# Rope key tables computed in the transpose phase instead of in the rope key phase

## The chip, the cores and the metric

The kernel runs on the 8 NeuronCores of one Trainium2 chip, the same program on each. Two cores share a batch element; each core computes 1024 of its 2048 positions. The metric is the device time in microseconds (us) of the slowest core, from the first to the last instruction and what lies around them; lower is better.

## The reference, cut to what matters

One layer of a transformer-like block over x (4, 2048, 2048): RMSNorm, an input projection, two attentions, an output projection, a gated FFN with a short convolution. The change touches the rotary part of the shared key:

```python
def rope_tables(positions):
    half = MLA_ROPE_DIM // 2                      # 32
    inv_freq = ROPE_THETA ** (-jnp.arange(half) / half)
    ang = positions[..., None] * inv_freq
    return jnp.cos(ang), jnp.sin(ang)

def apply_rope(x, cos, sin):
    x1, x2 = jnp.split(x, 2, axis=-1)
    return jnp.concatenate([x1 * cos - x2 * sin, x1 * sin + x2 * cos], axis=-1)

h = rmsnorm(x, g_attn_pre)
proj = h @ w_in        # columns: q | k | v | q-latent | kv-latent | k_rope (64)
k_rope = apply_rope(k_rope, cos, sin)
```

## The kernel before

The program is straight-line code in phases, parted by `P.barrier()`: every engine waits there until all others and all transfers are done. Each `P.op` waits, by semaphores, for the last writer of what it reads and for the last writer and readers of what it writes, on its own engine too (TensorE excepted). Each engine executes its instructions in program order; so does each queue that issues transfers (SP's and POOL's).

**Phase A1, transposes (lines 319 to 399).** Activations arrive as 25 blocks of 128 positions in seven groups: four groups of four blocks of the whole context ("c"), two of four of the core's own positions ("o"), one block of halo ("h"). `a1_stage1(gi)` does, block by block: load to `xa` (issued on SP, into one of four buffers), sum of squares on ScalarE (line 357, `junkA`), reciprocal root by Ln and Exp on ScalarE (308, 309), scaling to bfloat16 on VectorE (line 360, `xbt`). `a1_stage2(gi)` transposes the group's 16 column blocks k on TensorE (line 374) into PSUM bank k % 8 and copies each out, even k on ScalarE (line 390), odd k on VectorE (line 392), to `xT_ctx` or `xT_own`. The order of the program is stage1(0), then for each gi: stage1(gi+1), stage2(gi). So on each engine the copies of group gi stand behind the norm work of group gi+1 and ahead of that of group gi+2, and the transposes of k = 8 to 15 need banks that the copies of k = 0 to 7 free.

**Phase A2, rope key (lines 404 to 463).** POOL issues three loads of the 64 rope columns of `w_in` (`wkr`, and `wkrs` in two halves with the rotation's halves exchanged), one behind the other on one channel. Then, for each of four pieces n of 512 positions: `make_tables` loads the positions to 64 partitions (SP), computes on VectorE the angle (lines 422, 423) and twice, for the cosine and for the sine, its reduction to the range of Sin (lines 427 to 435: nine operations), each followed by a Sin on ScalarE (line 436), and a sign for the sine (438). All share one buffer record `B_tab`, so each operation waits for the one ahead. TensorE makes the two projections of the piece in PSUM banks 6 and 7 (line 456, 16 matmuls each); VectorE multiplies them by the tables and adds (lines 460 to 462, `krT`). A barrier ends it. Then POOL issues the first `stg` load, and the projections of k, v and the latents follow (line 516 on). `make_tables` is used a second time, for the queries, ahead of the second attention.

Of the kernel before, what the change touches and what calls it, by code (L numbers as in the profile page):

```python
# [27 lines left out]
GCQ, GCKV, GOSB, GOMLA, GFP, CB, CW0, CW1, CW2, INVF, SGN, NG = 0, 4, 6, 14, 22, 38, 126, 214, 302, 390, 391, 392  # L28
# [184 lines left out]
def build_program(stop=None):  # L213
    nc = bass.Bass("TRN2", target_bir_lowering=False)
    P = Prog(nc)
# [15 lines left out]
    pos_ctx = din("pos_ctx", [1, S], I32)  # L231
# [21 lines left out]
    gp = A("gp_s", [128, NG], F32)  # L253
# [4 lines left out]
    B_const = Buf()  # L258
# [13 lines left out]
    PB = [Buf(excl=True) for _ in range(8)]  # L272
# [4 lines left out]
    def PS(i, lo, hi, p0=0, p1=128):  # L277
        return PST(i)[p0:p1, i % 4, lo:hi]
# [26 lines left out]
    AR = Arena(nc, lo, nc.sbuf_top)  # L305
# [5 lines left out]
    def dump(name, ap_sb, shape, rd):  # L311
# [23 lines left out]
    chg = P.chan("gb")  # L335
    P.dma("sp", gpre_b[:], bass.AP(grow, 0, [[0, 128], [1, D]]), [], [B_gb], chg)
    B_ss = [Buf() for _ in range(64)]
    groups = [("c", g) for g in range(4)] + [("o", g) for g in range(2)] + [("h", 0)]
    blkc = [0]
    evc = [0]  # L340

    def a1_stage1(gi):
        kind, g = groups[gi]
        nb = 1 if kind == "h" else 4
        for i in range(nb):
            xi = i
            bi_ = 4 * (gi % 2) + i
            blk = blkc[0]
            blkc[0] += 1
            if kind == "c":  # L350
                src = x_ctx.ap()[(4 * g + i) * 128:(4 * g + i + 1) * 128, :]
            elif kind == "o":
                src = x_own.ap()[(4 * g + i) * 128:(4 * g + i + 1) * 128, :]
            else:
                src = x_halo.ap()
            P.dma("sp", xa[xi][:], src, [], [B_xa[xi]], ch_xa[xi])
            P.op("act", lambda e: e.activation(junkA[:], xa[xi][:], AF.Square, accum_out=ssA[:, blk:blk + 1]),
                 [B_xa[xi]], [B_junk, B_ss[blk]])
            rsqrt_ops(rsA[:, blk:blk + 1], ssA[:, blk:blk + 1], 1.0 / D, [B_ss[blk]], [B_ss[blk]])
            P.op("dve", lambda e: e.scalar_tensor_tensor(xbt[bi_][:], xa[xi][:], rsA[:, blk:blk + 1], gpre_b[:], ALU.mult, ALU.mult),  # L360
                 [B_xa[xi], B_ss[blk], B_gb], [B_xb[bi_]])

    def a1_stage2(gi):
        kind, g = groups[gi]
        nb = 1 if kind == "h" else 4
        xs_ = [xbt[4 * (gi % 2) + i] for i in range(nb)]
        Bx = [B_xb[4 * (gi % 2) + i] for i in range(nb)]
        for k in range(16):
            bi = k % 8

            def tr(e):
                r = None
                for i in range(nb):
                    r = e.transpose(PSB(bi)[:, i * 128:(i + 1) * 128], xs_[i][:, k * 128:(k + 1) * 128], cbf[:, IDB, :])
                return r
            P.op("pe", tr, Bx + [B_const], [PB[bi]])
            eng = "act" if evc[0] % 2 == 0 else "dve"
            evc[0] += 1
            if kind == "c":
                o_ap, i_ap, wr = xT_ctx[:, k, g * 512:(g + 1) * 512], PSB(bi)[:, 0:512], [B_xTc[k][g]]  # L380
            elif kind == "o":
                o_ap = xT_own[:, k, 2 * g:2 * g + 2, 2:CH]
                i_ap = PSB(bi)[:, 0:512].rearrange("p (a b) -> p a b", b=256)
                wr = [B_xTo[k][2 * g], B_xTo[k][2 * g + 1]]
            else:
                o_ap = xT_own[:, k, :, 0:2]
                i_ap = PSB(bi)[:, 0:128].rearrange("p (s j) -> p s j", j=32)[:, :, 0:2]
                wr = [B_xTo[k][s] for s in range(4)]
            if eng == "act":
                P.op("act", lambda e: e.activation(o_ap, i_ap, AF.Copy), [PB[bi]], wr)  # L390
            else:
                P.op("dve", lambda e: e.tensor_copy(o_ap, i_ap), [PB[bi]], wr)

    a1_stage1(0)
    for gi in range(len(groups)):
        if gi + 1 < len(groups):
            a1_stage1(gi + 1)
        a1_stage2(gi)
    P.barrier()
    AR.release("xa0", "xa1", "xa2", "xa3", "xbt0", "xbt1", "xbt2", "xbt3", "xbt4", "xbt5", "xbt6", "xbt7", "junkA", "gpre_b")  # L400

    if stop_here("A1"):
# [5 lines left out]
    krT = AR.alloc("krT", [64, S], BF16)  # L408
    B_big = Buf()
    wkr = AR.alloc("wkr", [128, 16, 64], BF16)  # L410
    wkrs = AR.alloc("wkrs", [128, 16, 64], BF16)
# [4 lines left out]
    P.dma("pool", wkrs[:, :, 0:32], w_in_v[:, :, 3872:3904], [], [B_wkr], ch_wkr)  # L416
    P.dma("pool", wkrs[:, :, 32:64], w_in_v[:, :, 3840:3872], [], [B_wkr], ch_wkr)

    def make_tables(pos_ap_bcast, ncols, CC, SS, tmpf, tmpi, B_t, chp):
        posi, ang, a2, tf = tmpi, tmpf[0], tmpf[1], tmpf[2]  # L420
        P.dma("sp", posi[:, 0:ncols], pos_ap_bcast, [], [B_t], chp)
        P.op("dve", lambda e: e.tensor_copy(ang[:, 0:ncols], posi[:, 0:ncols]), [B_t], [B_t])
        P.op("dve", lambda e: e.tensor_scalar(ang[:, 0:ncols], ang[:, 0:ncols], gp[0:64, INVF:INVF + 1], None, ALU.mult),
             [B_t, B_const], [B_t])
        for shift, dst, sg in ((PI / 2, CC, False), (0.0, SS, True)):
            a2v, tfv, tiv = a2[:, 0:ncols], tf[:, 0:ncols], posi[:, 0:ncols]
            P.op("dve", lambda e: e.tensor_scalar(a2v, ang[:, 0:ncols], shift, None, ALU.add), [B_t], [B_t])
            P.op("dve", lambda e: e.tensor_scalar(tfv, a2v, 1.0 / (2 * PI), None, ALU.mult), [B_t], [B_t])
            P.op("dve", lambda e: e.tensor_copy(tiv, tfv), [B_t], [B_t])
            P.op("dve", lambda e: e.tensor_copy(tfv, tiv), [B_t], [B_t])  # L430
            P.op("dve", lambda e: e.scalar_tensor_tensor(a2v, tfv, -2 * PI, a2v, ALU.mult, ALU.add), [B_t], [B_t])
            P.op("dve", lambda e: e.tensor_single_scalar(tfv, a2v, PI, ALU.is_gt), [B_t], [B_t])
            P.op("dve", lambda e: e.scalar_tensor_tensor(a2v, tfv, -2 * PI, a2v, ALU.mult, ALU.add), [B_t], [B_t])
            P.op("dve", lambda e: e.tensor_single_scalar(tfv, a2v, -PI, ALU.is_lt), [B_t], [B_t])
            P.op("dve", lambda e: e.scalar_tensor_tensor(a2v, tfv, 2 * PI, a2v, ALU.mult, ALU.add), [B_t], [B_t])
            P.op("act", lambda e: e.activation(dst, a2v, AF.Sin), [B_t], [B_t])
            if sg:
                P.op("dve", lambda e: e.tensor_scalar(dst, dst, gp[0:64, SGN:SGN + 1], None, ALU.mult), [B_t, B_const], [B_t])

    tmpf = [AR.alloc(f"tbf{i}", [64, 512], F32) for i in range(3)]  # L440
    tmpi = AR.alloc("tbi", [64, 512], I32)
    CCc = AR.alloc("CCc", [64, 512], F32)
    SSc = AR.alloc("SSc", [64, 512], F32)
    t1k = AR.alloc("t1k", [64, 512], F32)
    t2k = AR.alloc("t2k", [64, 512], F32)
    B_tab = Buf()
    B_t12 = Buf()
    chp = P.chan("pos")
    for n in range(4):
        make_tables(bass.AP(pos_ctx, n * 512, [[0, 64], [1, 512]]), 512, CCc[:], SSc[:], tmpf, tmpi, B_tab, chp)  # L450
        b1, b2 = 6, 7
        for bb, wsel in ((b1, wkr), (b2, wkrs)):
            def mm(e):
                r = None
                for k in range(16):
                    r = e.matmul(PS(bb, 0, 512, 0, 64), wsel[:, k, :], xT_ctx[:, k, n * 512:(n + 1) * 512],
                                 start=(k == 0), stop=(k == 15))
                return r
            P.op("pe", mm, [B_wkr] + [B_xTc[k][n] for k in range(16)], [PB[bb]])
        P.op("dve", lambda e: e.tensor_tensor(t1k[:], PS(b1, 0, 512, 0, 64), CCc[:], ALU.mult), [PB[b1], B_tab], [B_t12])  # L460
        P.op("dve", lambda e: e.tensor_tensor(t2k[:], PS(b2, 0, 512, 0, 64), SSc[:], ALU.mult), [PB[b2], B_tab], [B_t12])
        P.op("dve", lambda e: e.tensor_tensor(krT[:, n * 512:(n + 1) * 512], t1k[:], t2k[:], ALU.add), [B_t12], [B_big])
    P.barrier()
    AR.release("wkr", "wkrs", "tbf0", "tbf1", "tbf2", "tbi", "CCc", "SSc", "t1k", "t2k")
    stg = [AR.alloc(f"stg{i}", [128, 16, 256], BF16) for i in range(2)]
    B_stg = [Buf() for _ in range(2)]
    ch_stg = [P.chan(f"stg{i}") for i in range(2)]
# [256 lines left out]
    for t in range(nst + 7):  # L724
        if t < nst:
            h, s, kb, c = steps[t]
# [19 lines left out]
    tmpi = AR.alloc("toi", [64, 4 * CHP], I32)  # L746
# [553 lines left out]
```

How the kernel before makes its waits and increments, by code:

```python
    def _wait_need(self, e, need):  # L72
        seen = self.seen[e]
        for sem, val in need.items():
            if seen.get(sem, 0) >= val:
                continue
            self.eng[e].wait_ge(sem, val)
            seen[sem] = val
            self.nwaits += 1
# [48 lines left out]
    def op(self, e, fn, reads=(), writes=()):  # L128
        self._collect(e, reads, writes)
        ins = fn(self.eng[e])
        self.cnt[e] += 1
        tok = (self.sem[e], self.cnt[e])
        ins.then_inc(self.sem[e], 1)
        self._record(tok, reads, writes)
        self.nops += 1
        return tok
# [1 line left out]
    def dma(self, q, out, in_, reads, writes, chan):  # L138
        self._collect(q, reads, writes, extra=(chan.last,))
        ins = self.eng[q].dma_start(out=out, in_=in_)
        chan.count += 1
        tok = (chan.sem, 16 * chan.count)
        ins.then_inc(chan.sem, 16)
        chan.last = tok
        self._record(tok, reads, writes)
        self.nops += 1
        return tok
```

## Time and profile before

| | us |
|---|---|
| time, median of 2 runs (2720.73 to 2721.01) | 2720.87 |
| time of the profiled execution | 2723.46 |
| its span on the slowest core (core 7) | 2722.4 |
| spans of the 8 cores | 2693.8 to 2722.4 |
| TensorE busy with matmuls, core 7 | 2260.3 (83%) |
| VectorE busy | 957.3 (35%) |
| ScalarE busy | 878.6 (32%) |

All rows below are of the slowest core. Times of day in them are us from the start of its span. PE is TensorE's matmuls, PEld its weight loads, DVE VectorE, ACT ScalarE, POOL and SP the two engines that issue transfers; L392 is line 392 of the kernel. In square brackets stands how long the engine had been idle before an instruction, and what released it.

### The profile page before, as it was taken

What the parts mean: (1) busy time and instruction counts of PE and PEld (TensorE: products, weight loads), DVE (VectorE), ACT (ScalarE), POOL (GpSimd) and SP (SyncE); (2) the same over time, 40 slices, a digit from 0 to 9 for tenths busy, and PEclk for the clock granted to TensorE, in tenths of its full rate; (3) what the DMA queues carried; (4) which work ended last, traced back from release to release, by engine and by line L of the source; (5) the groups of instructions that cost most, each with busy time, mean ns of one, the idle gap of its engine ahead of it and who ended that gap; (6) DMA issues with size and microseconds to landing.
All of it is one profiled execution on the core that took longest, in us unless ns stands there. A gap on an engine that the chain in (4) does not pass through costs nothing.

```text
span 2722.4 us, 44604 instructions; the slowest of 8 cores (2693.8 to 2722.4 us)
## 1 busy us (share of the span) xinstructions
PE 2260.3 (83%) x16598; PEld 1575.0 (58%) x16598; DVE 957.3 (35%) x1573; ACT 878.6 (32%) x1825; POOL 195.8 (7%) x185
## 2 busy tenths in 40 slices
PE   1446999679899992999993887999999999999962
PEld 1422487444444441445441445888888887888852
DVE  4662111135555564212116343444444443000032
ACT  5700011236556671444454232222222221111110
POOL 0000000000000000000000000111111111111100
PEclk9668999889999996989895998999999999999975
DMA  7513232130010002110007634887878786777725
GB/s 236 174 14 47 32 47 32 16 51 9 9 17 1 1 2 35 13 13 7 7 1 124 170 124 55 79 78 73 78 76 77 72 78 61 70 75 75 73 56 205
DMA packets 344883, 167.68 MB, mean 62 GB/s; under 512 B 309280, under 2 KB 334240, under 8 KB 336608
## 3 DMA queue, kind: packets, MB, share of 16 engines
q0 software_dynamic: 334624, 97.00, 35.7%
q1 hardware_dynamic: 10048, 67.82, 7.4%
q8 instruction: 138, 2.26, 0.4%
q14 instruction: 73, 0.60, 0.1%
HBM read 245.02 MB, written 16.78 MB: 96 GB/s over the span
## 4 chain that ended last, share of the span: by engine, by line
PE 76%; DVE 8%; DMA 7%; ACT 4%; issue 4%; DVEq 0%; SPq 0%; ACTq 0%; POOL 0%; POOLq 0%
PE psA L1099 11%; PE psB L1099 11%; PE psA L1157 10%; PE psA L1010 5%; PE psB L300 5%; PE psB L711 3%; PE psA L874 2%; PE psB L644 2%; PE psA L516 2%; PE psB L528 2%; PE psA L528 2%; PE psB L516 2%; PE psB L691 2%; PE psA L893 2%; PE psA L873 2%
## 5 line engine op out<-in xcount | busy, mean ns | idle before, releaser
L1157 PE MATMUL psA<-G,wd 128*128 128x256 bf16 x2816 | 317.0, 274 | 7.8 <-DVE G L1112 5.8
L1099 PE MATMUL psA<-h2T,wu 128*128 128x258 bf16 x2816 | 318.9, 274 | 4.4 <-DVE A L1107 2.9
L1099 PE MATMUL psB<-h2T,wu 128*128 128x258 bf16 x2816 | 316.9, 273 | 0.0
L1157 PEld LDWEIGHTS psA<-G,wd 128*128 128x128 bf16 x2816 | 276.3, 98 | 42.2 <-issue 9.1
L1099 PEld LDWEIGHTS psA<-h2T,wu 128*128 128x128 bf16 x2816 | 276.4, 98 | 40.1 <-issue 4.9
L1099 PEld LDWEIGHTS psB<-h2T,wu 128*128 128x128 bf16 x2816 | 275.5, 98 | 34.2
L300 PE MATMUL psB<-v_sb,cbf_s 128*128 128x512 bf16 x654 | 194.1, 378 | 3.7 <-DVE qT L647 3.7
L694 DVE CAST chi<-psB 1x258 bf16<-1x258 f32 x288 | 119.5, 415 | 150.6 <-PE psB L711 97.2
L698 ACT ACTIVATE EC<-psB 128x258 f32<-128x258 f32 x320 | 119.4, 381 | 139.6 <-PE psB L688 72.7
L140 POOL DMA_DIRECT2D wu<-w_up x88 | 100.5, 1142 | 723.7 <-DMA wu<-w_up 341.5
L882 ACT ACTIVATE Pm<-psA 128x258 bf16<-128x258 f32 x320 | 116.6, 385 | 101.8 <-PE psA L874 48.9
L1010 PE MATMUL psA<-wo,mixT 128*128 128x512 bf16 x512 | 114.9, 386 | 31.9 <-DVE mixH L964 17.4
L1105 ACT ACTIVATE A<-psB,gp_s 128x1032 f32<-128x1032 f32 x44 | 53.4, 1214 | 258.7 <-PE psB L1099 258.7
L1180 DVE SCALAR_TENSOR_TENSOR y2T<-y2T,gp_s,rbF 128x1024 f32<-128x1024 f32 x16 | 19.2, 1280 | 326.3 <-ACT rbF L309 326.3
L703 DVE TENSOR_TENSOR Am<-EZ,EC 128x258 bf16<-128x258 f32 x320 | 128.1, 406 | 0.4 <-ACT EC L698 0.4
L1107 DVE SCALAR_TENSOR_TENSOR A<-psB,gp_s,A 128x1024 f32<-128x1024 f32 x44 | 56.5, 1284 | 194.9 <-ACT A L1105 185.4
L1105 ACT ACTIVATE A<-psA,gp_s 128x1032 f32<-128x1032 f32 x44 | 53.4, 1214 | 219.7 <-PE psA L1099 219.7
L1160 ACT ACTIVATE y2T<-psA 128x256 f32<-128x256 f32 x64 | 24.6, 385 | 281.5 <-PE psB L1141 204.9
L873 PE MATMUL psA<-qn,kn 128*128 128x258 bf16 x320 | 92.6, 289 | 22.0 <-ACT Pm L882 20.1
L678 ACT ACTIVATE EZ<-psA 128x516 f32<-128x516 f32 x160 | 95.8, 599 | 35.7 <-PE psA L670 35.7
L1107 DVE SCALAR_TENSOR_TENSOR A<-psA,gp_s,A 128x1024 f32<-128x1024 f32 x44 | 56.5, 1284 | 142.2 <-ACT A L1105 138.9
L679 ACT ACTIVATE SP<-EZ 128x516 bf16<-128x516 f32 x160 | 101.7, 636 | 14.7
(206 smaller groups left out, 3238.7 us busy)
## 6 DMA issues: line engine op xcount, KB each, us to landing
wu<-w_up POOLq DMA_DIRECT2D x88, 512.0 KB, 6.9
wd<-w_down POOLq DMA_DIRECT2D x32, 704.0 KB, 9.1
xa<-x_ctx SPq DMA_DIRECT2D x16, 1024.0 KB, 8.6
stg<-w_in POOLq DMA_DIRECT2D x11, 1024.0 KB, 9.4
xa<-x_own SPq DMA_DIRECT2D x8, 1024.0 KB, 7.7
wo<-w_o POOLq DMA_DIRECT2D x4, 2048.0 KB, 34.1
xr<-x_own SPq DMA_DIRECT2D x8, 1024.0 KB, 7.0
x1s<-t SPq DMA_DIRECT2D x8, 1024.0 KB, 4.7
```

The source lines that it names most:

```text
L300: r = e.matmul(PS(7, 0, 512), cbf[:, ONES, :], src_ap, start=True, stop=True)
L516: r = e.matmul(PS(b, 0, 512), st[:, k, m * 128:(m + 1) * 128], xT_ctx[:, k, n * 512:(n + 1) * 512], start=(k == 0), stop=(k == 15))
L528: r = e.matmul(PS(b, 0, 256), xT_ctx[:, k, tb * 128:(tb + 1) * 128], st[:, k, :], start=(k == 0), stop=(k == 15))
L694: P.op("dve", lambda e: e.tensor_copy(chi[:], PS(CBK[z], 0, CH, 0, 1)), [PB[CBK[z]]], [B_car])
L698: P.op("act", lambda e: e.activation(EC[z][:], PS(CBK[z], 0, CH), AF.Exp), [PB[CBK[z]]], [B_EC[z]])
L703: P.op("dve", lambda e: e.tensor_tensor(Am[z][:], EZ[u % 3][:, i % 2, 0:CH], EC[z][:], ALU.mult), [B_EZ[u % 3], B_EC[z]], [B_Am[z]])
L873: e.matmul(PS(SB_[z], 0, CH), kn[hi][:, kb * 128:(kb + 1) * 128], qn[hi][:, s, 0:CH], start=True, stop=False)
L882: P.op("act", lambda e: e.activation(Pm[w][:], PS(SB_[z], 0, CH), AF.Exp, scale=SC_ML), [PB[SB_[z]]], [B_Pm[w]])
L1010: r = e.matmul(PS(n, 0, 512), lhs, wo[:, f, n * 512:(n + 1) * 512], start=(f == 0), stop=(f == 15))
L1099: r = e.matmul(PS(base + s, 0, CH), wu[i][hh][:, k, :], h2T[:, k, s, 0:CH], start=(k == 0), stop=(k == 15))
L1107: P.op("dve", lambda e: e.scalar_tensor_tensor(A1[hh][:], U[:, :, 1:257], gp[:, CW1 + col:CW1 + col + 1], A0[hh][:, :, 2:CH], ALU.mult, AL ...
L1157: r = e.matmul(PS(b, 0, 256), wd[i][:, c, :], G[:, c, s * 256:(s + 1) * 256], start=(c == 0), stop=(c == NCT - 1))
```

## The change

The position loads and the 20 VectorE operations for each of the four pieces go from phase A2 into phase A1: for gi = 0 to 3 they are put between `a1_stage1(gi + 1)` and `a1_stage2(gi)`, writing the reduced angles to two tables `CCf` and `SSf` for all 2048 positions. The eight Sin operations and the four sign operations go to the end of phase A1, ahead of its barrier. All pieces share one buffer record (`_btab`). In phase A2 only the weight loads, the projections and the three VectorE operations per piece remain; the products are written over the tables, so that the buffers `CCc`, `SSc`, `t1k`, `t2k` and one temporary are gone. `make_tables` now does both reductions and then both Sin operations.

```diff
+    def tables_pre(pos_ap_bcast, ncols, CC, SS, tmpf, tmpi, B_t, chp, te):
+        posi, ang, tf = tmpi, tmpf[0], tmpf[1]
+        P.dma("sp", posi[:, 0:ncols], pos_ap_bcast, [], [B_t], chp)
+        P.op(te, lambda e: e.tensor_copy(ang[:, 0:ncols], posi[:, 0:ncols]), [B_t], [B_t])
+        P.op(te, lambda e: e.tensor_scalar(ang[:, 0:ncols], ang[:, 0:ncols], gp[0:64, INVF:INVF + 1], None, ALU.mult),
+             [B_t, B_const], [B_t])
+        def fma(a2v, tfv, c):
+            if te == "dve":
+                P.op(te, lambda e: e.scalar_tensor_tensor(a2v, tfv, c, a2v, ALU.mult, ALU.add), [B_t], [B_t])
...
+        for shift, dst in ((PI / 2, CC), (0.0, SS)):
+            a2v, tfv, tiv = dst, tf[:, 0:ncols], posi[:, 0:ncols]
+            P.op(te, lambda e: e.tensor_scalar(a2v, ang[:, 0:ncols], shift, None, ALU.add), [B_t], [B_t])
+            P.op(te, lambda e: e.tensor_scalar(tfv, a2v, 1.0 / (2 * PI), None, ALU.mult), [B_t], [B_t])
+            P.op(te, lambda e: e.tensor_copy(tiv, tfv), [B_t], [B_t])
+            P.op(te, lambda e: e.tensor_copy(tfv, tiv), [B_t], [B_t])
+            fma(a2v, tfv, -2 * PI)
+            P.op(te, lambda e: e.tensor_single_scalar(tfv, a2v, PI, ALU.is_gt), [B_t], [B_t])
+            fma(a2v, tfv, -2 * PI)
+            P.op(te, lambda e: e.tensor_single_scalar(tfv, a2v, -PI, ALU.is_lt), [B_t], [B_t])
+            fma(a2v, tfv, 2 * PI)
+
+    def tables_sin(CC, SS, B_t, te):
+        P.op("act", lambda e: e.activation(CC, CC, AF.Sin), [B_t], [B_t])
+        P.op("act", lambda e: e.activation(SS, SS, AF.Sin), [B_t], [B_t])
+        P.op(te, lambda e: e.tensor_scalar(SS, SS, gp[0:64, SGN:SGN + 1], None, ALU.mult), [B_t, B_const], [B_t])
+
+    def make_tables(pos_ap_bcast, ncols, CC, SS, tmpf, tmpi, B_t, chp):
+        tables_pre(pos_ap_bcast, ncols, CC, SS, tmpf, tmpi, B_t, chp, "dve")
+        tables_sin(CC, SS, B_t, "dve")
...
+    CCf = AR.alloc("CCf", [64, S], F32, top=True)
+    SSf = AR.alloc("SSf", [64, S], F32, top=True)
+    tmpfA = [AR.alloc(f"tbf{i}", [64, 512], F32) for i in range(2)]
+    tmpiA = AR.alloc("tbi", [64, 512], I32)
+    _btab = Buf()
+    B_tabf = [_btab] * 4
+    chp = P.chan("pos")
+    def tab_pre(n):
+        tables_pre(bass.AP(pos_ctx, n * 512, [[0, 64], [1, 512]]), 512, CCf[:, n * 512:(n + 1) * 512],
+                   SSf[:, n * 512:(n + 1) * 512], tmpfA, tmpiA, B_tabf[n], chp, "dve")
...
         if gi + 1 < len(groups):
             a1_stage1(gi + 1)
+        if gi < 4:
+            tab_pre(gi)
         a1_stage2(gi)
+    for n in range(4):
+        tables_sin(CCf[:, n * 512:(n + 1) * 512], SSf[:, n * 512:(n + 1) * 512], B_tabf[n], "dve")
     P.barrier()
...
     for n in range(4):
-        make_tables(bass.AP(pos_ctx, n * 512, [[0, 64], [1, 512]]), 512, CCc[:], SSc[:], tmpf, tmpi, B_tab, chp)
+        CCc = CCf[:, n * 512:(n + 1) * 512]
+        SSc = SSf[:, n * 512:(n + 1) * 512]
         b1, b2 = 6, 7
...
-        P.op("dve", lambda e: e.tensor_tensor(t1k[:], PS(b1, 0, 512, 0, 64), CCc[:], ALU.mult), [PB[b1], B_tab], [B_t12])
-        P.op("dve", lambda e: e.tensor_tensor(t2k[:], PS(b2, 0, 512, 0, 64), SSc[:], ALU.mult), [PB[b2], B_tab], [B_t12])
-        P.op("dve", lambda e: e.tensor_tensor(krT[:, n * 512:(n + 1) * 512], t1k[:], t2k[:], ALU.add), [B_t12], [B_big])
+        P.op("dve", lambda e: e.tensor_tensor(CCc, PS(b1, 0, 512, 0, 64), CCc, ALU.mult), [PB[b1], B_tab], [B_t12])
+        P.op("dve", lambda e: e.tensor_tensor(SSc, PS(b2, 0, 512, 0, 64), SSc, ALU.mult), [PB[b2], B_tab], [B_t12])
+        P.op("dve", lambda e: e.tensor_tensor(krT[:, n * 512:(n + 1) * 512], CCc, SSc, ALU.add), [B_t12], [B_big])
     P.barrier()
```

## Rows read from the trace of the kernel before

**Rows 1.** The page's chain of work that ended last, shares by engine.

```profile
PE 76%; DVE 8%; DMA 7%; ACT 4%; issue 4%; DVEq 0%; SPq 0%; ACTq 0%; POOL 0%; POOLq 0%
```

**Rows 2.** Stages: window, length, busy us (instructions) by engine, clock, DMA share, GB/s.

```profile
54.60:71.33 16.73, 5.97 (x67) 5.59 (x65) 12.34 (x13) 13.81 (x26) 0.00 (x0) 0.62 0.72 218
132.60:217.20 84.60, 35.40 (x128) 16.11 (x128) 50.48 (x97) 6.33 (x9) 3.56 (x3) 0.69 0.16 13
230.00:342.00 112.00, 111.94 (x514) 50.57 (x515) 11.07 (x16) 8.96 (x15) 3.43 (x3) 0.99 0.28 36
```

**Rows 3.** The chain in one group of phase A1: start, us, what.

```profile
67.45 0.43 DVE xT_ctx L392
...
71.33 2.00 ACT junkA L357 x2
```

**Rows 4.** Timeline of the same group: start, us, engine, line, operation.

```profile
65.19 2.35 DVE L360 SCALAR_TENSOR_TENSOR xbt<-xa,rsA,gpre_b 128x2048 bf16<-128x2048 f32 x1 [0.22 <-ACT rsA L309]
...
67.45 0.75 DVE L392 COPY xT_ctx<-psA 128x512 bf16<-128x512 bf16 x2
68.02 1.44 PE L374 MATMUL psA<-cbf_s,xbt 128*128 128x128 bf16 x12 [1.79 <-DVE xT_ctx L392]
...
69.12 0.60 ACT L390 ACTIVATE xT_ctx<-psA 128x512 bf16<-128x512 bf16 x1 [1.67 <-PE psA L374]
```

**Rows 5.** Timeline, phase A2: the tables of the third piece.

```profile
181.66 0.42 DVE L422 CAST tbf<-tbi 64x512 f32<-64x512 int32 x1 [2.39 <-DMA tbi<-pos_ctx]
...
187.49 0.68 DVE L435 SCALAR_TENSOR_TENSOR tbf<-tbf,tbf 64x512 f32<-64x512 f32 x1
189.00 0.42 DVE L427 TENSOR_SCALAR tbf<-tbf 64x512 f32<-64x512 f32 x1 [0.83 <-ACT CCc L436]
...
193.71 0.68 DVE L435 SCALAR_TENSOR_TENSOR tbf<-tbf,tbf 64x512 f32<-64x512 f32 x1
194.49 0.63 ACT L436 ACTIVATE SSc<-tbf 64x512 f32<-64x512 f32 x1 [5.59 <-DVE tbf L435]
195.23 0.48 DVE L438 TENSOR_SCALAR SSc<-SSc,gp_s 64x512 f32<-64x512 f32 x1 [0.83 <-ACT SSc L436]
195.81 0.68 DVE L460 TENSOR_TENSOR t1k<-psB,CCc 64x512 f32<-64x512 f32 x1
```

**Rows 6.** Timeline: from the end of phase A1 to the first pieces.

```profile
132.20 0.42 DVE L392 COPY xT_own<-psB 128x8 bf16<-128x8 bf16 x2
133.54 1.27 POOL L140 DMA_DIRECT2D wkr<-w_in  x1 [123.13 <-DVE xT_own L392]
143.03 1.28 ACT L436 ACT_TABLE_LOAD   x1 [10.55 <-DVE tbf L435]
144.33 0.63 ACT L436 ACTIVATE CCc<-tbf 64x512 f32<-64x512 f32 x1
148.58 6.41 PE L456 MATMUL psB<-xT_ctx,wkr 128*64 128x512 bf16 x16 [16.30 <-DVE tbf L432]
154.83 3.62 PE L456 MATMUL psB<-xT_ctx,wkrs 128*64 128x512 bf16 x16
158.28 3.62 PE L456 MATMUL psB<-xT_ctx,wkr 128*64 128x512 bf16 x16
158.62 0.68 DVE L461 TENSOR_TENSOR t2k<-psB,SSc 64x512 f32<-64x512 f32 x1 [2.77 <-PE psB L456]
```

**Rows 7.** Timeline: the last operation of the rope key phase.

```profile
216.28 0.68 DVE L462 TENSOR_TENSOR krT<-t1k,t2k 64x512 bf16<-64x512 f32 x1
```

**Rows 8.** Timeline: POOL's issue of a load of `stg`, after the rope key phase.

```profile
259.71 1.14 POOL L140 DMA_DIRECT2D stg<-w_in  x1 [39.81 <-PE psB L516]
```

**Rows 9.** DMA issues to 300 us: engine, count, size, median us to landing.

```profile
wkr<-w_in POOLq DMA_DIRECT2D x1, 256.0 KB, 5.4
wkrs<-w_in POOLq DMA_DIRECT2D x2, 128.0 KB, 4.2
...
hf_s<-hflag SPq DMA_DIRECT2D x1, 4.0 KB, 1.6
```

More of the change, by code:

```diff
@@ L317, in dump @@
         dbg_outs[name] = P.dma("sp", t.ap(), tv, [dbg_buf], [], dbg_ch[0])
+    def tables_pre(pos_ap_bcast, ncols, CC, SS, tmpf, tmpi, B_t, chp, te):
[7 more added lines that the diff above has]
+                P.op(te, lambda e: e.scalar_tensor_tensor(a2v, tfv, c, a2v, ALU.mult, ALU.add), [B_t], [B_t])
+            else:
+                P.op(te, lambda e: e.tensor_scalar(tfv, tfv, c, None, ALU.mult), [B_t], [B_t])
+                P.op(te, lambda e: e.tensor_tensor(a2v, a2v, tfv, ALU.add), [B_t], [B_t])
+        for shift, dst in ((PI / 2, CC), (0.0, SS)):
[16 more added lines that the diff above has]
+        tables_sin(CC, SS, B_t, "dve")
     xT_ctx = AR.alloc("xT_ctx", [128, 16, S], BF16)
@@ L397, in build_program @@
             a1_stage1(gi + 1)
+        if gi < 4:
+            tab_pre(gi)
         a1_stage2(gi)
+    for n in range(4):
+        tables_sin(CCf[:, n * 512:(n + 1) * 512], SSf[:, n * 512:(n + 1) * 512], B_tabf[n], "dve")
     P.barrier()
+    AR.release("tbf0", "tbf1", "tbi")
     AR.release("xa0", "xa1", "xa2", "xa3", "xbt0", "xbt1", "xbt2", "xbt3", "xbt4", "xbt5", "xbt6", "xbt7", "junkA", "gpre_b")
@@ L417, in build_program @@
     P.dma("pool", wkrs[:, :, 32:64], w_in_v[:, :, 3840:3872], [], [B_wkr], ch_wkr)
[L419 to L445, printed above, removed]
     B_tab = Buf()
     B_t12 = Buf()
-    chp = P.chan("pos")
     for n in range(4):
-        make_tables(bass.AP(pos_ctx, n * 512, [[0, 64], [1, 512]]), 512, CCc[:], SSc[:], tmpf, tmpi, B_tab, chp)
+        CCc = CCf[:, n * 512:(n + 1) * 512]
@@ L459, in build_program @@
             P.op("pe", mm, [B_wkr] + [B_xTc[k][n] for k in range(16)], [PB[bb]])
-        P.op("dve", lambda e: e.tensor_tensor(t1k[:], PS(b1, 0, 512, 0, 64), CCc[:], ALU.mult), [PB[b1], B_tab], [B_t12])
-        P.op("dve", lambda e: e.tensor_tensor(t2k[:], PS(b2, 0, 512, 0, 64), SSc[:], ALU.mult), [PB[b2], B_tab], [B_t12])
-        P.op("dve", lambda e: e.tensor_tensor(krT[:, n * 512:(n + 1) * 512], t1k[:], t2k[:], ALU.add), [B_t12], [B_big])
+        P.op("dve", lambda e: e.tensor_tensor(CCc, PS(b1, 0, 512, 0, 64), CCc, ALU.mult), [PB[b1], B_tab], [B_t12])
+        P.op("dve", lambda e: e.tensor_tensor(SSc, PS(b2, 0, 512, 0, 64), SSc, ALU.mult), [PB[b2], B_tab], [B_t12])
+        P.op("dve", lambda e: e.tensor_tensor(krT[:, n * 512:(n + 1) * 512], CCc, SSc, ALU.add), [B_t12], [B_big])
     P.barrier()
-    AR.release("wkr", "wkrs", "tbf0", "tbf1", "tbf2", "tbi", "CCc", "SSc", "t1k", "t2k")
+    AR.release("wkr", "wkrs", "CCf", "SSf")
     stg = [AR.alloc(f"stg{i}", [128, 16, 256], BF16) for i in range(2)]
```

## The prediction

> **What bounds the kernel now.** I read the page first. TensorE carries three quarters of the chain that ended last [rows 1], but that is a mean over phases; the change touches only the first 217 us, so I cut these into stages. In phase A1 neither TensorE nor VectorE is full: a steady group of four blocks takes 16.73 us, with TensorE busy 6.0, VectorE 12.3 and ScalarE 13.8 [rows 2]. VectorE is idle 4.4 us of it, so it looks as if it had room. The rope key stage, 84.6 us long, has TensorE busy 35.4 and VectorE 50.5 [rows 2]: there VectorE's tables keep TensorE waiting. Next, the chain of waits within one A1 group, to see who sets the 16.73 us. It runs from VectorE's copy at 67.45 over the transposes behind it to ScalarE's first square of the next group at 71.33 [rows 3]. The timeline shows how: the scaling of the fourth block ends on VectorE at 67.54 (65.19 + 2.35), the copies of the odd banks begin in that moment, TensorE has waited 1.79 us for them, and ScalarE 1.67 us for TensorE [rows 4]. So VectorE, though not full, is on the path between its last scaling and its first copy; there is no gap in that place. Its idle time lies elsewhere, where it waits for ScalarE.
>
> **What goes in: phase A1.** `tab_pre(gi)` stands just in that place: behind the scalings of group gi+1, ahead of the odd copies of group gi. Its price comes from the third piece, on which nothing disturbs VectorE [rows 5]. The conversion, the frequency and the first reduction run from 181.66 to the end of line 435 (187.49 + 0.68 = 188.17): 6.51 us. The second reduction runs from 189.00 to 193.71 + 0.68 = 194.39: 5.39 us. Between two dependent operations lies 0.10 us (195.23 + 0.48 to 195.81), here twice. Together 12.1 us for 20 operations. Queued behind them on VectorE are the eight odd copies; for the first of these waits TensorE's k = 9, whose bank is not free, behind that in TensorE's order k = 10, and for this ScalarE's sixth copy, behind which stand the squares of the next group but one. ScalarE can copy k = 0 to 8 meanwhile, but it does this already in the shadow of the last scaling and then waits [rows 4]. So all 12.1 us go into the group's time, four times: **+48.4 us**.
>
> The four position loads cost nothing, for these reasons. On SP each stands behind the block loads of group gi+1; the first is issued right behind the last of these, which must land, be squared (2.0 us [rows 3]) and be scaled (2.35 us [rows 4]) before VectorE comes to the tables; at the same delay it has over 4 us to spare. The later ones wait on SP for the tables ahead, and the next block loads queue behind them; but these need buffers that VectorE frees only after those tables and the copies behind them, so SP is not the later. If that cover were gone, VectorE would wait for a load as it did in the old phase A2, 2.39 us a piece [rows 5].
>
> **What goes in: the Sin tail.** Behind the last copies, with nothing else left in the phase, come one table load, 143.03 to 144.33 = 1.30 us [rows 6], and four times: Sin 0.73, Sin and the way to VectorE 0.74 (194.49 to 195.23), sign and the way back 0.58 (195.23 to 195.81) [rows 5]; the pieces are serial because they share one record. 1.30 + 4 x 2.05 = 9.5. ScalarE is done 0.1 us ahead of VectorE there: **+9.4 us**.
>
> The rows put Sin directly behind the load. The Trainium skill ("ScalarE: Activation LUTs", section "What ACT_TABLE_LOAD costs") counts 1.28 us for the load and a drain, 2.66 us in all, which speaks a little against the change; by it the sum would be 1.4 us higher, but the load in this trace shows no such drain, and I keep 1.30.
>
> **What comes out: the rope key stage.** It lasts from the end of A1 at 132.62 (132.20 + 0.42) to 216.28 + 0.68 = 216.96 [rows 6, 7]: 84.3 us. What remains is this. The three weight loads follow on the barrier, one behind the other; the first matmul stands at 148.58, 16.0 us after the barrier [rows 6]. In the kernel before, the tables of the first piece ran beside that wait; now nothing does, so it stands bare in full. Then eight sets of 16 matmuls, back to back: VectorE's work per piece is three operations of about 0.8 us each, less than the 6.9 us of two sets, and it frees one bank while TensorE fills the other. The first set begins at the lower of the clock's two levels (1.2 against 2.4 GHz) and takes 6.25 us (148.58 to 154.83); the ones behind it without a gap start 3.45 us apart (154.83 to 158.28) [rows 6]. 6.25 + 7 x 3.45 = 30.4. The tail: the product follows a set's end by 0.34 us (154.83 + 3.45 to 158.62), then 0.79 to the sum and 0.68 for it: 1.8. New stage: 16.0 + 30.4 + 1.8 = 48.2; **-36.1 us**.
>
> Here a page sees a further gain. The Trainium skill ("SBUF — State Buffer", section "SBUF: two separate sides") says that VectorE's fast single-source operations lock GpSimd, which writes the descriptors of its own queue, out of a shared port, and gives 3.1 us for a 0.62 us transfer. By that page, as an estimate, three loads could save 3 x 2.5 = 7.5 us once VectorE is still. The trace does not show such a stretch in POOL's own issues: 1.27 us for the first weight load [rows 6], 1.14 for a larger one at a quiet VectorE later [rows 8]. I put the gain at nothing and keep it as a rival.
>
> **What is unchanged.** The first `stg` load still waits for the barrier. TensorE is idle ahead of it in either kernel, so the k projections start at the lower clock as they did. The later `make_tables` has the same operations in another order: both reductions, then both Sin; no cover and no wait changes, 0 (at most 0.2 us gained). Buffers dropped and others at the top of the memory cost nothing: they are address choices.
>
> **The sum.** 48.4 + 9.4 - 36.1 = +21.7 us. The work was moved from a place where 16 us of it lay beside the weight loads, to one where none of it lies beside anything. On the profiled execution's own time that is 2723.46 + 21.7 = 2745.2; the median lies 2.6 us below that execution, so 2720.87 + 21.7 = 2742.6. I take 2742.
>
> **Bounds of what the trace does not show.** The tables on VectorE under A1's DMA load (share 0.72; in the old place they ran at 0.16 [rows 2]): the 14 single-source operations of a set take 0.42, the two-source ones 0.68 [rows 5]; at worst all take 0.68: 4 x 14 x 0.26 = +14.6. At best nothing. I take nothing: no row shows VectorE slowed by a transfer. TensorE's clock in the rope stage: at worst all eight sets run at the lower level, 2 x 3.45 each: 55.2 - 30.4 = +24.8; at best none does: 27.6 - 30.4 = -2.8. I take the rows. The weight loads: at best each lands in the 1.6 us of the smallest load: (5.4 - 1.6) + 2 x (4.2 - 1.6) = -9.0 [rows 9]; at worst as now.
>
> **Rivals.**
>
> 1. *Hidden after all (the other side: faster).* VectorE's idle 4.4 us per group takes up part of the tables, or the path has slack that the chain does not show. The point from which it decides: a set must cost A1 less than (36.1 - 9.4) / 4 = 6.7 of its 12.1 us. If all hides, 36.1 - 9.4 = 26.7 less: 2694; if only the idle time is used, 4 x 4.4 = 17.6 less than my sum: 2725, about no change. For it: DVE at 12.3 of 16.7. Against: the order of the queue, and a chain without a gap. 6 in 100.
> 2. *Weight loads shorter with VectorE still* (the mechanism of the page above): down to 9.0 less, 2734. Against: POOL's issues hardly differ [rows 6, 8]. 4 in 100.
> 3. *Slower tables under A1's transfers, or a late first position load:* up to +14.6, 2757; of 2.39 us a piece for the loads, 9.6 in all, 2752. 7 in 100.
> 4. *The rope stage stays at the lower clock:* up to +24.8, 2767. Against: the second set already ran at 3.45 us [rows 6], and the dense stage behind it at 0.99 of full clock [rows 2]. 5 in 100.
>
> My forecast: 78 in 100, its own range 2736 to 2749. That the change does not do what it says I exclude: the operations of the tables are the same, only moved.
>
> **How the numbers follow.** The range reaches to 2733 (rival 2 in full) and to 2752 (about half of rival 3): 78 + 4 + 3 = 85 in 100. Faster or slower by over 2%, about what a measurement of this kernel can tell from no change, means below 2666 or above 2775. No case alone gets there: not the best of rival 1; above it only rivals 3 and 4 together (2781). So 1 in 100 faster, 96 within, 3 slower.
>
> **What would show it.** In the new profile: A1's end near 190 instead of 132.6, with four groups of about 28.8 us in place of 16.7, ScalarE idle some 12 us in each until TensorE, TensorE until VectorE's copy of `xT_ctx`; eight Sin in one row behind the last copies, some 9 us; about 16 us of bare wait for `wkrs`; eight sets of matmuls in 30 us with clock near full after the first; the last `krT` near 238 instead of 217, and all later phases later by the same 21 to 22 us. Wrong it would be if the four groups grew by clearly less than 12 us each, if the first matmul came much sooner than 16 us after the barrier, or if a later phase changed its length.

## The result, and the profile after

| | before | after |
|---|---|---|
| median of all runs, us (10 and 11 runs) | 2722.74 | 2740.98 |
| time of the profiled execution | 2723.46 | 2738.64 |
| spans of the 8 cores there | 2693.8 to 2722.4 | 2720.2 to 2737.6 |
| mean of these 8 spans | 2708.2 | 2730.0 |

The ratio after to before is 1.0064, with a 95% interval of 1.0051 to 1.0076; it leaves disturbed runs out. The changed kernel is a little slower: by the ratio 0.0064 x 2722 = 17 us (14 to 21). The mean over the cores moved by 21.8 us.

The cores run the same program, but differ by some us in when blocks land, so one core against another is a poor measure of a stage. This table is the mean of all 8 cores of the profiled executions, worked out from the first (or last) instruction of each stage in each core's trace, in us from the start of its span:

| stage begins | before | after | difference |
|---|---|---|---|
| last copy of phase A1 | 130.3 | 178.6 | +48.3 |
| first rope key matmul | 146.5 | 204.8 | +58.3 |
| last `krT` | 213.8 | 235.3 | +21.5 |
| first k projection | 226.4 | 248.2 | +21.8 |
| first up-projection of the FFN | 1657.9 | 1679.6 | +21.7 |
| end of the span | 2708.2 | 2730.0 | +21.8 |

All of the difference has arisen by the last `krT`, and no later stage of the table changed. (That the later rows agree to 0.1 us is partly chance: the stretch from the first k projection to the first up-projection takes 1431.5 us before and 1431.4 after, but between 1423 and 1434 in those experiments below that leave it alone. So stage times up to `krT` are the better measure, and the experiments are read by them.) Now the slowest core's trace. First the stages: one group of phase A1, from a group's first square to that of the next, and the rope key stage. Columns as in [rows 2].

```profile
64.00:92.60 28.60, 6.04 (x71) 5.66 (x69) 22.37 (x33) 13.80 (x25) 0.00 (x0) 0.58 0.50 152
186.08:232.68 46.60, 29.29 (x128) 14.50 (x128) 8.20 (x12) 0.00 (x0) 3.56 (x3) 0.80 0.24 12
```

Against [rows 2] the group took 28.60 us for 16.73, with the same work of TensorE and ScalarE (6.0 and 13.8) and 10.0 us more of VectorE. So VectorE did more *and* the group grew by more than that: none of the former idle time was filled. The chain of waits shows the same pitch in the second, third and fourth of the groups that carry tables (start, us, what; a group's first square):

```profile
64.08 2.00 ACT junkA L401 x2
...
92.66 2.00 ACT junkA L401 x2
...
121.62 2.00 ACT junkA L401 x2
...
150.20 2.00 ACT junkA L401 x2
```

28.58, 28.96 and 28.58 us. The timeline of one such group shows the place (start, us, engine, line, operation; in brackets the idle time before):

```profile
74.58 2.35 DVE L404 SCALAR_TENSOR_TENSOR xbt<-xa,rsA,gpre_b 128x2048 bf16<-128x2048 f32 x1 [0.22 <-ACT rsA L309]
76.85 0.41 DVE L322 CAST tbf<-tbi 64x512 f32<-64x512 int32 x1
...
88.19 0.68 DVE L327 SCALAR_TENSOR_TENSOR SSf<-tbf,SSf 64x512 f32<-64x512 f32 x1
88.80 0.74 DVE L436 COPY xT_ctx<-psA 128x512 bf16<-128x512 bf16 x2
89.35 1.44 PE L418 MATMUL psA<-cbf_s,xbt 128*128 128x128 bf16 x12 [13.66 <-DVE xT_ctx L436]
90.46 0.60 ACT L434 ACTIVATE xT_ctx<-psA 128x512 bf16<-128x512 bf16 x1 [13.55 <-PE psA L418]
92.66 1.90 ACT L401 ACTIVATE junkA<-xa 128x2048 bf16<-128x2048 f32 x1
...
176.19 0.42 DVE L436 COPY xT_own<-psB 128x8 bf16<-128x8 bf16 x2
176.48 1.28 ACT L345 ACT_TABLE_LOAD   x1
...
185.60 0.48 DVE L347 TENSOR_SCALAR SSf<-SSf,gp_s 64x512 f32<-64x512 f32 x1 [1.55 <-ACT SSf L346]
187.06 1.27 POOL L140 DMA_DIRECT2D wkr<-w_in  x1 [176.95 <-DVE SSf L347]
...
201.74 5.12 PE L478 MATMUL psB<-xT_ctx,wkr 128*64 128x512 bf16 x16 [25.48 <-DMA wkrs<-w_in]
206.69 3.62 PE L478 MATMUL psB<-xT_ctx,wkrs 128*64 128x512 bf16 x16
...
227.41 3.62 PE L478 MATMUL psB<-xT_ctx,wkrs 128*64 128x512 bf16 x16
...
232.00 0.68 DVE L484 TENSOR_TENSOR krT<-CCf,SSf 64x512 bf16<-64x512 f32 x1
```

The tables stand from 76.85 to 88.87 between the last scaling and the first odd copies. TensorE waited 13.66 us for these copies (1.79 in [rows 4]) and ScalarE 13.55 for TensorE (1.67 there): 11.87 and 11.88 us more each. Then come the Sin tail, to 186.08, a bare wait to 201.74 for three weight loads that nothing accompanies, and eight matmul sets without a gap.

### The profile page after: what moved, and what is told of

It is laid out like the page before. It is cut to its first block, busy times and chain, and to the rows that moved or that the text cites. A ratio compares the mean times of both kernels' runs of the same rounds, so it can differ in the third digit from the quotient of the medians.

```text
span 2737.6 us, 44581 instructions; the slowest of 8 cores (2720.2 to 2737.6 us)
## 1 busy us (share of the span) xinstructions
PE 2254.1 (82%) x16598; PEld 1570.0 (57%) x16598; DVE 956.9 (35%) x1573; ACT 876.5 (32%) x1825; POOL 195.8 (7%) x185
## 4 chain that ended last, share of the span: by engine, by line
PE 78%; DVE 8%; DMA 5%; ACT 4%; issue 4%; DVEq 0%; SPq 0%; ACTq 0%; POOL 0%; POOLq 0%
PE psA L1121 11%; PE psA L1179 11%; PE psB L1121 11%; PE psA L1032 5%; PE psB L300 5%; PE psB L733 3%; PE psA L896 3%; PE psB L666 2%; PE psA L538 2%; PE psA L550 2%; PE psB L550 2%; PE psA L915 2%; PE psB L538 2%; PE psB L713 2%; PE psA L895 2%
## 5 line engine op out<-in xcount | busy, mean ns | idle before, releaser
L716 DVE CAST chi<-psB 1x258 bf16<-1x258 f32 x288 | 119.6, 415 | 150.3 <-PE psB L733 94.7
L418 PE MATMUL psA<-cbf_s,xbt 128*128 128x128 bf16 x200 | 21.3, 278 | 139.3 <-DVE xT_ctx L436 55.4
```

Source lines behind the costliest of these rows:

```text
L716: P.op("dve", lambda e: e.tensor_copy(chi[:], PS(CBK[z], 0, CH, 0, 1)), [PB[CBK[z]]], [B_car])
```

## The experiments

The theory, *place*: VectorE's idle time in a group is out of the tables' reach, because they stand, in VectorE's order, on the path from scaling to copy; so each set costs its full 12 us, and the rope stage gives back only what was not already beside the weight loads. The rival, *room*: what is lost is a matter of how full VectorE is, or of tables and transfers hindering one another, whatever the place.

**1. The tables' price in phase A1.** Their VectorE work and their position loads are left out (POOL sets the tables to zero); all else stays.

```diff
+    P.op("pool", lambda e: e.memset(CCf[:], 0.0), [], [_btab])
+    P.op("pool", lambda e: e.memset(SSf[:], 0.0), [_btab], [_btab])
...
-        if gi < 4:
-            tab_pre(gi)
```

> The changed kernel without the four position loads and the 80 VectorE operations of the tables in phase A1 (they are left out; the two tables are set to zero by POOL, so the rope key is not rotated); the Sin tail and the rest stay. Theory 'the place' (each set stands in full on the chain between VectorE's last scaling and its first odd copy): phase A1 falls back to 16.7 us a group and its copies end near 131 us instead of 179, 4 x 11.9 = 47.6 us less, time near 2693. Rival 'the room' (part of the growth comes from something else that came with the move, such as the queue of SP or the clock of the transposes): groups stay longer than 16.7 us, time clearly above 2700.

Ratio to the kernel before 0.9876 (0.9837 to 0.9915). The last copy of A1 stood at 129.0 (mean of cores) for 178.6 in the changed kernel: 49.6 us for four sets, 12.4 each. The chain of this run, first squares of three groups, 16.73 us apart again as before the change:

```profile
69.93 2.00 ACT junkA L403 x2
...
86.66 2.00 ACT junkA L403 x2
...
103.38 2.00 ACT junkA L403 x2
```

The four sets thus cost everything they take, 12.0 us each and scatter (A1 ends 1.3 us earlier here than in the kernel before). That does not yet tell place from room.

**2. Same work, other place.** The tables go behind the copies of the group, still on VectorE.

```diff
-        if gi < 4:
-            tab_pre(gi)
         a1_stage2(gi)
+        if gi < 4:
+            tab_pre(gi)
```

> The same 80 operations, only moved: each set behind the odd copies of its group instead of ahead of them, where VectorE waited 2.5 us for ScalarE. Theory 'the place': the set now delays the four scalings of the group after next instead of the copies. VectorE can use the 2.5 us of idle time there, no more, since its whole work of a group (12.3 + 12.0 and the waits within the copies) is above 16.7 us; a group takes about 26 us instead of 28.6, four times 2.4 us less, so about 10 us less: 2731. Rival 'the room' (idle VectorE time anywhere can be used once the set is out of the copies' way): 4 x 4.4 = 17.6 us less, 2723. Rival 'only the sum of VectorE's work counts': no change, 2741.

Ratio 1.0010 (0.9983 to 1.0038). A1's last copy came 15.6 us earlier than in the changed kernel: between the two expectations (10 by place, 17.6 by room), and nearer to the rival's. Windows of two groups, then VectorE's timeline:

```profile
78.33:103.47 25.14, 6.11 (x71) 5.55 (x68) 21.85 (x33) 13.79 (x24) 0.00 (x0) 0.59 0.54 166
103.47:128.76 25.29, 5.96 (x55) 5.75 (x56) 22.05 (x33) 13.78 (x24) 0.00 (x0) 0.60 0.56 172
```

```profile
88.48 9.12 DVE L404 SCALAR_TENSOR_TENSOR xbt<-xa,rsA,gpre_b 128x2048 bf16<-128x2048 f32 x4
97.53 0.74 DVE L436 COPY xT_ctx<-psA 128x512 bf16<-128x512 bf16 x2
...
101.82 0.42 DVE L322 CAST tbf<-tbi 64x512 f32<-64x512 int32 x1
...
113.17 0.68 DVE L327 SCALAR_TENSOR_TENSOR SSf<-tbf,SSf 64x512 f32<-64x512 f32 x1
113.78 4.60 DVE L404 SCALAR_TENSOR_TENSOR xbt<-xa,rsA,gpre_b 128x2048 bf16<-128x2048 f32 x2
```

The same 20 operations cost 25.2 - 16.7 = 8.5 us a set here and 12 in their old place: so place it is that decides how much of the idle time they can use. In this order ScalarE goes on with the next group's squares while VectorE makes tables, and the four scalings then follow back to back (9.12 us in one piece) instead of at ScalarE's pace, 2.58 us apart. From scaling to scaling VectorE has scalings, copies and tables for 9.1 + 4.2 + 12.0 = 25.3 us (88.48 to 113.78), with no wait but the short ones within the copies and the 0.1 us between dependent table operations: it is now itself the bound of the group. There the rival has its share: in this order a full VectorE sets the 25 us. Whether an order that fills the short waits too would get below that was not tried. The expectation by place had put too little on the gain of scalings back to back.

**3. The Sin tail beside the weight wait.** The Sin operations go to the rope loop, with a record of their own for each piece.

```diff
-    for n in range(4):
-        tables_sin(CCf[:, n * 512:(n + 1) * 512], SSf[:, n * 512:(n + 1) * 512], B_tabf[n], "dve")
     P.barrier()
...
+        B_tab = Buf()
+        tables_sin(CCc, SSc, B_tab, "dve")
```

> The changed kernel with the eight Sin and four sign operations moved from the end of phase A1 into the rope key stage, with a record of their own for each piece. Theory: the tail of 9.4 us stood bare; in the rope stage it runs beside the 15.7 us wait for the weight loads, so 9.4 us less: 2731.5. Rival: a wait of the same length takes its place (the first product waits for the tables): no change, 2741.

Ratio 1.0006 (0.9981 to 1.0030); the last `krT` came 11.2 us earlier than in the changed kernel: the tail of 9.4, some 1 us in A1's own end, and scatter. Timeline of core 7:

```profile
176.09 1.28 ACT L345 ACT_TABLE_LOAD   x1 [0.32 <-DVE xT_own L436]
176.89 1.27 POOL L140 DMA_DIRECT2D wkr<-w_in  x1 [167.00 <-DVE xT_own L436]
...
181.84 0.63 ACT L346 ACTIVATE SSf<-SSf 64x512 f32<-64x512 f32 x1
...
191.66 2.74 PE L478 MATMUL psB<-xT_ctx,wkr 128*64 128x512 bf16 x6 [16.10 <-DMA wkrs<-w_in]
```

All eight Sin run inside the 16.10 us for which TensorE waits for the weights anyway. The 9.4 us tail was real, and it cost time because it stood ahead of the barrier; as a serial row of 9.4 us it would have fitted into that wait too, so the separate records are not what the gain rests on.

**4. The weight loads early, in either kernel.** The three loads are issued at the start of A1, into buffers at the top of the memory: once in the changed kernel, once in the kernel before.

```diff
+    wkr = AR.alloc("wkr", [128, 16, 64], BF16, top=True)
+    wkrs = AR.alloc("wkrs", [128, 16, 64], BF16, top=True)
...
+    P.dma("pool", wkr[:], w_in_v[:, :, 3840:3904], [], [B_wkr], ch_wkr)
...
     groups = [("c", g) for g in range(4)] + [("o", g) for g in range(2)] + [("h", 0)]
```

> The changed kernel with the three weight loads of the rope key issued at the start of phase A1 instead of behind its barrier. Theory: with the tables gone from the rope stage, the 15.7 us from the barrier to the first matmul stand bare, so they all go: 2741 - 15.5 = 2725. Rival: the block loads of A1 get slower by it or another wait takes its place: less than half of that.

> The kernel before with the same early weight loads. Theory: there the wait for the weights was covered by the tables of the first piece (on VectorE until 151.9 us, first matmul at 148.6); only what the first two sets of matmuls made VectorE wait behind that is won, 3.2 + 2.8 us and some: about 6.5 us less, 2716. Rival (the weight wait is paid in full in the kernel before too): 15.5 us less, 2707.

For neither was there a ratio with an interval (the medians of four runs each are 2730.9 and 2719.3 us), so stage times decide. In the changed kernel the first rope matmul came 15.0 us earlier and the last `krT` 14.3; A1 did not move (179.3 for 178.6). In the kernel before, the first matmul came 15.0 us earlier as well (131.5 for 146.5), but the last `krT` only 6.1. Core 3 of the latter:

```profile
132.99 5.30 PE L456 MATMUL psB<-xT_ctx,wkr 128*64 128x512 bf16 x16 [1.12 <-DVE xT_own L400]
...
135.93 0.42 DVE L422 CAST tbf<-tbi 64x512 f32<-64x512 int32 x1 [3.72 <-DMA tbi<-pos_ctx]
```

The matmuls start at once, and then VectorE's tables set the pace. So the same wait is worth 14 us where it stands bare and 6 where tables lie beside it: the change had given up this cover, worth some 15.0 - 6.1 = 8.9 us.

**5. The tables on another engine.** All table operations go to POOL (where each fused multiply-and-add is two operations), the position loads to POOL's queue.

```diff
-        P.dma("sp", posi[:, 0:ncols], pos_ap_bcast, [], [B_t], chp)
+        P.dma("pool" if te == "pool" else "sp", posi[:, 0:ncols], pos_ap_bcast, [], [B_t], chp)
...
-                   SSf[:, n * 512:(n + 1) * 512], tmpfA, tmpiA, B_tabf[n], chp, "dve")
+                   SSf[:, n * 512:(n + 1) * 512], tmpfA, tmpiA, B_tabf[n], chpq, "pool")
```

> The changed kernel with the table operations and the position loads in phase A1 given to POOL, which has nothing else to do there (26 operations a set instead of 20, since the multiply-add is two). Theory 'the place': VectorE's copies follow its scalings again, groups take 16.7 us, A1's copies end near 131, time near 2741 - 47.6 = 2693. That holds while a POOL operation takes below about 0.7 us (104 operations and four loads between 40 and 131 us); no row shows one; at 1.3 us POOL would end near 190 and the gain be gone. Rival: VectorE and POOL hinder each other, the scalings (2.35 us) or the copies get longer and the groups stay above 16.7 us.

Ratio 1.0180 (1.0141 to 1.0219). A1's last copy stood at 133.4, 4.4 us later than without tables (129.0) and 45.2 earlier than with them on VectorE, in the main as place has it. But POOL was far from done: on core 7 its 104 operations ended at 213.9. Groups of instructions by line on POOL (core 7: line, operation, count | busy us, mean ns), POOL's timeline beside a busy VectorE, and the wait of ScalarE for it:

```profile
L329 POOL TENSOR_SCALAR tbf<-tbf 64x512 f32<-64x512 f32 x24 | 43.8, 1824 | 3.7 <-POOL tbf L337 1.3 <-POOL tbf L339 1.2 <-POOL tbf L341 1.2
```

```profile
64.39 3.34 POOL L339 TENSOR_SCALAR tbf<-SSf 64x512 f32<-64x512 f32 x1 [0.16 <-POOL SSf L330]
67.89 1.49 POOL L329 TENSOR_SCALAR tbf<-tbf 64x512 f32<-64x512 f32 x1 [0.15 <-POOL tbf L339]
```

```profile
ACT L345 <- POOL SSf L330: 81.9, 1, 81.9
```

ScalarE waits 81.9 us for the last table; the expectation had named the price per operation up to which this way would pay, and POOL is well above it.

**6. Everything at once, with POOL.** Experiments 3, 4 and 5 together, and the first `stg` load issued ahead of the rope stage.

```diff
+    load_job(0)
     for n in range(4):
...
+        B_tab = Buf()
+        tables_sin(CCc, SSc, B_tab, "dve")
```

> All of it together: tables of phase A1 on POOL, Sin in the rope stage, the rope key's weights loaded during A1, and the first load of stg issued at the barrier ahead of the rope stage instead of behind it. Theory: A1 ends near 132, the rope stage takes about 33 us with nothing to wait for, the k projections start near 166 instead of 230 in the kernel before: 64 us less than before, about 2657 (2.4% faster). If POOL's operations are slow (over 0.7 us), its tables end after A1 and the gain shrinks by as much; rival: the early loads collide with A1's block loads, and A1 grows.

No ratio with an interval; the profiled execution took 2775.2 us. The condition that the expectation put on it, a POOL quick enough, is false: TensorE waits here for POOL as ScalarE does above (119.6 us on core 5), and the first rope matmul stands at 246.8. A miss, with the cause of experiment 5. What the expectation said of the stretch behind held: from there to the last `krT` it was 31.1 us for the 33 named, and the first k projection followed at once, its `stg` load long landed.

**7. Three moves, tables on VectorE.** Experiments 2, 3 and 4 (the first of its two kernels) together on the changed kernel, to see whether the terms add; the diff is the three above.

> The changed kernel with three of the earlier moves together: tables behind the odd copies, Sin in the rope stage, weight loads early. Theory: the three terms are of different stretches and add: 15.6 (A1), 11.2 (tail and what followed) and 15.0 (weight wait), together 41 us off the changed kernel's 2741, near 2700, or 0.992 of the kernel before; the last krT near 195 us instead of 235 (changed) and 214 (before). Rival: Sin loses its cover once the weights are early and the first product waits for it: some 6 us less gain.

Ratio 0.9908 (0.9876 to 0.9939). The last `krT` stood at 197.4, 37.9 us earlier than in the changed kernel; singly the three had given 15.2 (the last `krT` of experiment 2 at 220.1), 11.2 and 14.3, in sum 40.7. They nearly add. The 2.8 us that are missing are not the rival's (a first product that waits for Sin): they lie in A1, whose last copy stood at 166.3 here and at 163.0 in experiment 2. In its chain the matmul sets follow on A1 almost at once:

```profile
166.40 0.54 PE psA L426 x4
167.79 0.88 issue
168.67 29.32 PE psB L478 x128
...
200.16 13.47 DMA stg<-w_in
```

What is left bare now is the next load behind the next barrier, `stg`.

**8. Tables where VectorE is idle.** The tables leave A1 altogether: each piece's tables are made at the head of a k projection job, the rope projection of the piece stands behind the job, and the barrier of the old rope stage is gone (one stands ahead of the kv latent instead). A second thing changes with it: the first `stg` load is issued in A1's fourth group.

```diff
+        if gi == 3:
+            load_job(0)
...
-        if gi < 4:
-            tab_pre(gi)
...
+        if kind == "k":
+            rope_tables_n(g)
...
+            rope_key(g)
...
+        if kind == "ckv":
+            P.barrier()
```

> The tables in neither place: phase A1 as in the kernel before, the rope key stage as a phase of its own gone. The first load of stg is issued during A1's fourth group; the tables of piece n stand on VectorE and ScalarE at the head of the n-th k projection job, its two sets of projections on TensorE behind that job. A barrier is added ahead of the kv latent, where buffers change hands. Theory: during the k projections VectorE and ScalarE are busy some 10% each and the copies have eight banks to wait in (8 x 3.45 = 27.6 us, more than the 15 us of a table set), so the tables are hidden; what remains of the rope stage on TensorE is 8 x 3.45 = 27.6 us. The k projections start near 132 us instead of 226 (mean of the cores, kernel before), and the first query projection near 132 + 323 + 28 + 2 = 485 instead of 549: 64 us less than the kernel before, 2657, ratio 0.976. Rival: the tables hold up the copies, TensorE waits for banks four times some 10 us, 2697.

Ratio 0.9781 (0.9757 to 0.9804), median 2666.22 us: 2.2% faster than the kernel before, the best of all. Core 0, the same length of stage as the last of [rows 2], which there held k projections alone:

```profile
160.00:272.00 112.00, 111.21 (x508) 51.20 (x516) 46.38 (x85) 11.72 (x20) 4.58 (x4) 1.00 0.29 33
```

```profile
164.63 3.64 PE L480 MATMUL psA<-xT_ctx,wkr 128*64 128x512 bf16 x16
168.11 3.62 PE L480 MATMUL psA<-xT_ctx,wkrs 128*64 128x512 bf16 x16
```

VectorE's 46.38 us in this window (11.07 in [rows 2]) hide behind a TensorE busy for 111.21 of 112: the rival, a TensorE that waits for banks, fell. The rope projections cost their two sets a piece at full clock (164.63 to 168.11, to 171.73) and little more: the k projections and these take 140.1 us (mean of the cores), and their 32 + 8 sets of 16 matmuls at 3.45 us are 138.0. At most 2.1 us are left for all else, the tables among it.

The total is not the tables' alone. From A1's last copy to the first k projection it is 0.9 us now and was 96.1: the rope stage, and 12.6 us from the last `krT` over the barrier and the bare `stg` load. The k projections with the rope projections in them take 27.4 us more (140.1 for 112.7), and A1 ends 5.0 us later (135.3 for 130.3). In sum 95.2 - 27.4 - 5.0 = 62.8 us: the first v projection stands at 276.3 for 339.1. At the first up-projection of the FFN 56.6 us are left (1601.3 for 1657.9), where the expectation had 64 less at the first query projection. How much of A1's 5.0 us is the early load's, and where the last 6 us went, was not tried.

## Why the prediction was right

**A1: +48.4 predicted, +48.3 measured** (mean of cores); 11.9 to 12.2 us a group on the slowest core for the 12.1 of the sum. The step from a timeline without a gap at one place to "all of it goes into the group" held, and experiment 2 shows that it was the place: the same work costs 8.5 us a set elsewhere.

**Sin tail: +9.4 predicted, 9.47 measured** (176.61 to 186.08). The first Sin starts 1.30 us after the load here too (176.48 to 177.78). The drain that the Trainium skill counts ("ScalarE: Activation LUTs", section "What ACT_TABLE_LOAD costs"), 1.38 us more, is again not seen.

**Rope key stage: 48.2 predicted, 46.6 on the slowest core** (186.08 to 232.68). By terms: the weight wait 15.66 for 16.0; the sets 201.74 to 227.41 + 3.45 = 29.1 for 30.4; the tail 1.8 for 1.8. The one mis-sized term is the first set, 4.95 us (201.74 to 206.69) for 6.25. The sum had taken it from the core where it was longest: on the 8 cores it took 4.87 to 6.25 before and 4.95 to 5.55 after. The windows show how much of it ran at either level of the clock (TensorE's granted clock is the third figure from the end, 0.50 being 1.2 GHz):

```profile
201.74:204.69 2.95, 2.95 (x7) 1.21 (x8) 0.00 (x0) 0.00 (x0) 0.00 (x0) 0.50 0.03 6
204.69:206.69 2.00, 2.00 (x10) 1.05 (x9) 0.00 (x0) 0.00 (x0) 0.00 (x0) 0.97 0.00 0
```

From A1's last copy to the last `krT` the mean over the cores fell from 83.5 to 56.7 us: -26.8 for the predicted 9.4 - 36.1 = -26.7. That it is met so closely is partly luck, since two errors offset: the first set was shorter, and on cores 6 and 7 the weight wait was longer, 20.6 and 18.6 us for the 14.9 to 16.0 of the other six. Why, was not tried.

One sentence of the prediction counts too much: that 16 us of the work lay beside the weight loads. By experiment 4 the wait of 15.0 us cost the kernel before 6.1 us all the same, so its cover was worth 8.9. The sum does not use the 16 us in that way; it takes the old stage as it was measured.

**The sum: +21.7 predicted, +21.8 in the mean span, +17 in the time.** The time is that of the slowest core, and this is the part that the sum did not see. Over the runs that such ratios rest on, the mean over the cores went from 2708.0 (15 runs of the kernel before beside the experiments) to 2728.7 (9 runs), by 20.7; the slowest core lay 15.0 us above this mean before and 9.8 after. Why the cores lie closer together was not tried; in the experiments this distance lay between 11.0 and 16.5, so scatter is not excluded. So 2742 was some 3 us more than these nine runs gave (median 2739.0). The interval of the ratio, 1.0051 to 1.0076, also tells the change from none far below the 2% that the prediction took for about the limit of a measurement.

**The rivals.** *Hidden after all* fell with the groups' 28.6 us; its kernel of truth is in experiment 2. *Weight loads shorter with VectorE still* fell: 15.66 us for the wait with VectorE idle, 16.0 with tables beside it, and the first issue took POOL 1.27 us either way [rows 6]. The locked port of the Trainium skill ("SBUF — State Buffer", section "SBUF: two separate sides") is thus not what these loads wait for in the main. *Slower tables under A1's transfers, or a late first position load* fell: 0.41 to 0.42 and 0.68 us per operation, as in [rows 5], at a DMA share of 0.50, and on none of the 8 cores did VectorE wait for a position load in A1. *Lower clock in the rope stage* fell: 3.45 us a set from the second set on.

## What to carry to other kernels

An engine that is idle a quarter of a loop has no room at a place where its order of instructions lies on the path: look at what stands directly before and behind the gap that you mean to fill, and who waits for the instruction behind it. Before you move work away from a wait, ask what that wait costs bare: here it cost 14 us bare and 6 beside the tables, and the loads could have been issued earlier in either kernel. The place to put VectorE's work is a stretch in which TensorE is full and VectorE not, and there four sets of tables of 12 us each cost at most 2.1 us together.

## What the runs showed of the hardware that was not expected

With VectorE quiet, POOL's operations on 64 x 512 elements in experiment 5 took 1.48 to 1.56 us (`TENSOR_SCALAR`), 1.25 (`TENSOR_TENSOR`) and 0.60 (`CAST`), where VectorE takes 0.41 to 0.48 for the first and third and 0.68 with two sources; beside VectorE's scalings one `TENSOR_SCALAR` took 3.34. The Trainium skill ("GPSIMD Engine Reference", section "4.1 Engine selection") puts operations with one input at about VectorE's pace and those with two at half of it; here the two-input operation took 1.25 for 0.68, which agrees, and the one-input `CAST` 0.60 for 0.42; but the one-input `TENSOR_SCALAR` took 1.49 for 0.42, 3.5 times as long, and there the measurement decides.

The hindrance goes both ways: next to POOL's tables one of VectorE's scalings took 3.11 us for 2.35:

```profile
60.70 2.42 DVE L405 SCALAR_TENSOR_TENSOR xbt<-xa,rsA,gpre_b 128x2048 bf16<-128x2048 f32 x1 [0.20 <-ACT rsA L309]
63.28 3.11 DVE L405 SCALAR_TENSOR_TENSOR xbt<-xa,rsA,gpre_b 128x2048 bf16<-128x2048 f32 x1 [0.16 <-DVE xbt L405]
```

This agrees with the Trainium skill ("SBUF — State Buffer", section "Who interferes with whom"), by which a VectorE operation with two inputs in SBUF and a GpSimd (POOL) one that reads there contend for a shared port. Which of the two holds the other up, no run here shows.

The loads of the rope weights, issued on POOL's queue among A1's block loads, took 34.4 us (`wkr`) and 9.6 (`wkrs`, median of two) to land in experiment 4, core 2, for 4.8 and 4.0 on the same core of the changed kernel. It cost nothing there, since nobody waited.
